# Sample attention with scaled probabilities and the cached values as the stationary operand

**Profile.** How to read it: one execution, slowest core, us unless ns; L and a number is a source line. 1 busy time by engine, 2 the same in 40 slices (tenths; PEclk the granted TensorE clock), 3 DMA queues, 4 the chain that set the end, 5 groups by cost and what they waited for, 6 DMA issues and landing times. The chain is left out here.

```text
span 2866.3 us, 39971 instructions
## 1 busy us (share of the span) xinstructions
PE 2603.8 (91%) x16468; PEld 2326.6 (81%) x16468; DVE 1359.8 (47%) x2369; ACT 992.7 (35%) x1691; POOL 632.3 (22%) x470
## 2 busy tenths in 40 slices
PE   2799999999998999986998989989299999999998
PEld 2799999988887799975776766658289999998886
DVE  6423333234543598986777723332523232333544
ACT  4333333333332323233666532221333333323332
POOL 5444333300001021831000000000633344320000
PEclk9899999999998999987999989999699999999999
DMA  2122122266542121213000334551011221227553
GB/s 88 41 82 78 61 78 72 88 229 218 209 142 64 49 95 63 78 51 120 23 31 30 111 105 167 178 190 45 22 61 63 91 78 61 78 68 264 187 205 145
DMA packets 153108, 294.26 MB, mean 103 GB/s; under 512 B 14032, under 2 KB 90456, under 8 KB 152928
## 3 DMA queue, kind: packets, MB, share of 16 engines
q1 hardware_dynamic: 146688, 268.12, 27.6%
q0 software_dynamic: 6240, 23.59, 2.2%
HBM read 237.26 MB, written 61.78 MB: 104 GB/s over the span
## 5 line engine op out<-in xcount | busy, mean ns | idle before, releaser
L720 DVE TENSOR_TENSOR f_dl<-f_raw_d,f_dh 128x2048 fp32r<-128x2048 f32 x66 | 151.3, 2293 | 274.1 <-ACT f_dh L568 274.1
L568 ACT ACTIVATE f_dh<-f_raw_d 128x2048 fp32r<-128x2048 f32 x66 | 126.5, 1916 | 321.6 <-PE f_pV L151 287.4
L149 PE MATMUL f_pX<-f_xop,f_g_shi 128*128 128x256 f32 (+1 forms) x528 | 159.4, 302 | 21.6 <-ACT f_gh L499 21.6
L499 ACT ACTIVATE f_gh<-f_pX 128x256 f32<-128x256 f32 (+1 forms) x132 | 54.1, 410 | 352.8 <-PE f_pX L151 352.7
L1897 PEld LDWEIGHTS t_po<-t_v,t_pT 128*128 128x128 f32 x1056 | 135.2, 194 | 33.8 <-DVE t_osb L1621 14.2
L150 PE MATMUL f_pX<-f_xop,f_g_shi 128*128 128x256 f32 (+1 forms) x528 | 158.5, 300 | 0.0
L151 PE MATMUL f_pX<-f_xop,f_g_slo 128*128 128x256 f32 (+1 forms) x528 | 158.4, 300 | 0.0
L1754 ACT ACTIVATE t_sc<-t_sc,t_small 128x640 f32<-128x640 f32 (+8 forms) x136 | 100.0, 735 | 165.8 <-DVE t_small L1682 130.2
L150 PE MATMUL f_pX<-f_xop,f_u_shi 128*128 128x256 f32 (+1 forms) x528 | 156.3, 296 | 0.0
L151 PE MATMUL f_pX<-f_xop,f_u_slo 128*128 128x256 f32 (+1 forms) x528 | 156.3, 296 | 0.0
L149 PE MATMUL f_pX<-f_xop,f_u_shi 128*128 128x256 f32 (+1 forms) x528 | 156.3, 296 | 0.0
(11 more groups left out here) (329 smaller groups left out, 8131.7 us busy)
## 6 DMA issues: line engine op xcount, KB each, us to landing
f_raw_d<-in_ffn_w_down SPq DMA_DIRECT2D x66, 1024.0 KB, 4.9
hid<-f_gh SPq DMA_DIRECT2D x22, 1152.0 KB, 8.8
f_raw_h<-hid SPq DMA_DIRECT2D x66, 384.0 KB, 5.5
f_g_raw<-in_ffn_w_gate SPq DMA_DIRECT2D x22, 1024.0 KB, 5.4
f_u_raw<-in_ffn_w_up SPq DMA_DIRECT2D x22, 1024.0 KB, 6.4
proj<-w_stage POOLq DMA_DIRECT2D x12, 1152.0 KB, 5.6
i_raw<-in_w_in SPq DMA_DIRECT2D x12, 1024.0 KB, 5.2
f_x<-in_x_prompt SPq DMA_DIRECT2D x16, 512.0 KB, 6.3
```

Of the source, the lines that this page charges most:

```text
L149: pe.matmul(out, a[0], b[0], start=first, stop=False, skip_group_check=goes_on)
L499: act.activation(dst, by_tile(pX[:, c, 0:N[c]]), ACT.Copy).then_inc(s_copy, 1)
L568: act.activation(d_hi[slot(q)][:], raw_d[slot(q)][:], ACT.Copy).then_inc(s_dhi, 1)
L720: dve.tensor_tensor(d_lo[slot(q)][:], raw_d[slot(q)][:], d_hi[slot(q)][:].bitcast(F32), ALU.subtract)
```

**Timings so far.**

| what | before |
|---|---|
| time, median of 3 (lowest to highest) | 2865.4 us (2864.28 to 2867.36) |
| the profiled execution's own time, and its span | 2869.77 us, 2866.3 us |
| TensorE busy over the span | 2603.8 us (91%) |
| VectorE, ScalarE busy | 1359.8 us (47%), 992.7 us (35%) |
| 1760 to 1800 us (sample items): TensorE, VectorE, ScalarE busy | 38.96, 13.27, 9.75 us of 40 |
| the same stretch: granted TensorE clock, DMA share | 1.00, 0.48 |
| 1640 to 1690 us (end of the prompt part): TensorE busy, clock | 42.42 us of 50, 0.93 |
| 1690 to 1720 us (entry into the sample items): TensorE busy, clock | 23.50 us of 30, 0.78 |
| turns of the output (L1845) between 1722 and 1894 us | 60 recorded, 9.2 us |

**Computes.**

```python
def _band_attn_sample(q, k_new, v_new, k_cache, v_cache, rel_bias):
    b, n, h, d = q.shape
    L = k_cache.shape[1]
    k = jnp.concatenate([k_cache, k_new], axis=1)
    v = jnp.concatenate([v_cache, v_new], axis=1)
    dist = (L + jnp.arange(n))[:, None] - jnp.arange(L + n)[None, :]
    sc = jnp.einsum('bqhd,bkhd->bhqk', q, k).astype(jnp.float32) * (d ** -0.5)
    sc = sc + _rel_bias(rel_bias, dist)[None]
    p = jax.nn.softmax(sc, axis=-1).astype(v.dtype)
    o = jnp.einsum('bhqk,bkhd->bqhd', p, v)
    return o.reshape(b, n, h * d)
```

**Patch.** A semaphore is added for the scaled probabilities. VectorE computes the reciprocal and multiplies the exponentials by it in the `turn` step, in place, and TensorE's turn waits for that. In the `value` step the cached values (128 keys x 128 columns, two heads) are the stationary operand, and the 32 columns of the turned probabilities of these two heads are the moving one: 4 pairs of heads x 5 blocks of keys. The result has output columns on partitions, so the turns of the output rows (`pe_rows`) and the scaled rows `osb` are gone from the sample part. `po` and `pm` take the results of even and odd items in turns, and the `out` step reads each head's 64x16 block from there.

```diff
--- before.py
+++ after.py
@@ -1434,6 +1434,7 @@
         s_bd = sem("block_queries")
         s_kc, s_vc = [sem(f"kc_loaded{i}") for i in range(2)], [sem(f"vc_loaded{i}") for i in range(2)]
         s_sr = sem("sample_rows_loaded")
+        s_nm = sem("sample_probabilities_scaled")
 
         heads, plan = attn_plan()
         NH = len(heads)
@@ -1607,10 +1608,10 @@
                     pool.wait_ge(s_bd, 3 * s + j + 1)
 
 
-        def diag(r):
-
-            a = pm[r * HD:(r + 1) * HD, 0:DEC_S]
-            return bass.AP(a.tensor, a.offset + r * DEC_S, [list(a.ap[0]), [P + 2 * DEC_S, HT], [1, DEC_S]])
+        def own_block(s, r):
+
+            a = (po, pm)[s % 2][r * HD:(r + 1) * HD, 0:P]
+            return a.rearrange("p (f c) -> p f c", c=2 * DEC_S)[:, :, r * DEC_S:(r + 1) * DEC_S]
 
         def dve_out(dve, key, n):
 
@@ -1724,6 +1725,10 @@
                     dve.wait_ge(s_mx, g + 1)
                     dve.tensor_scalar(small[:, 1, g % 4:g % 4 + 1], small[:, 0, g % 4:g % 4 + 1], -1.0, None, ALU.mult).then_inc(s_sc, 1)
                 elif e == "turn":
+                    dve.wait_ge(s_p, g + 1)
+                    dve.reciprocal(rec[:, n % 2, 0:1], sums[:, 0, s % H:s % H + 1]).then_inc(s_rc, 1)
+                    dve.wait_ge(s_rc, n + 1)
+                    dve.tensor_scalar(sc_of(g, 0, KS), sc_of(g, 0, KS), rec[:, n % 2, 0:1], None, ALU.mult).then_inc(s_nm, 1)
                     for j, u in enumerate(punits[s]):
                         if by_dve[u]:
                             dve.wait_ge(s_t, u + 1)
@@ -1732,20 +1737,13 @@
                                 dve.tensor_copy(pT[:, s % 2, 0:PAST], pt[u % 2][:]).then_inc(s_pt[1], 1)
                             else:
                                 dve.tensor_copy(pT[0:DEC_S, s % 2, PAST:PAST + P], pt[u % 2][0:DEC_S, 0:P]).then_inc(s_pt[1], 1)
-                elif e == "value":
-                    dve.wait_ge(s_o, g + 1)
-                    dve.reciprocal(rec[:, n % 2, 0:1], sums[:, 0, s % H:s % H + 1]).then_inc(s_rc, 1)
-                    dve.wait_ge(s_rc, n + 1)
-                    if s >= 2:
-                        dve.wait_ge(s_mf, misc[("so", s - 2)] + 1)
-                    dve.tensor_scalar(osb[:, n % 2, :], po[:], rec[:, n % 2, 0:1], None, ALU.mult).then_inc(s_os, 1)
-                else:
+                elif e == "out":
                     m = misc[("so", s)]
                     dve.wait_ge(s_ma, m + 1)
                     cs = slice(SEQ + b * DEC_S, SEQ + (b + 1) * DEC_S)
                     fs = slice(x * HT, (x + 1) * HT)
                     for r in range(2):
-                        i = dve.tensor_tensor(oT_lo[r * HD:(r + 1) * HD, fs, cs], diag(r),
+                        i = dve.tensor_tensor(oT_lo[r * HD:(r + 1) * HD, fs, cs], own_block(s, r),
                                               oT_hi[r * HD:(r + 1) * HD, fs, cs].bitcast(F32), ALU.subtract)
                     i.then_inc(s_ml, 1)
 
@@ -1820,10 +1818,10 @@
                             else:
                                 act.activation(pT[0:DEC_S, s % 2, PAST:PAST + P], pt[u % 2][0:DEC_S, 0:P], ACT.Copy).then_inc(s_pt[0], 1)
                 elif e == "out":
-                    act.wait_ge(s_mf, misc[("so", s)] + 1)
+                    act.wait_ge(s_o, g + 1)
                     cs = slice(SEQ + b * DEC_S, SEQ + (b + 1) * DEC_S)
                     for r in range(2):
-                        i = act.activation(oT_hi[r * HD:(r + 1) * HD, x * HT:(x + 1) * HT, cs], diag(r), ACT.Copy)
+                        i = act.activation(oT_hi[r * HD:(r + 1) * HD, x * HT:(x + 1) * HT, cs], own_block(s, r), ACT.Copy)
                     i.then_inc(s_ma, 1)
 
 
@@ -1935,22 +1933,31 @@
                                              selb[:, SELB_AT[NP] + c0:SELB_AT[NP] + c1], start=False, stop=True)
                     last.then_inc(s_s, 1)
                 elif e == "turn":
-                    pe.wait_ge(s_p, g + 1)
+                    pe.wait_ge(s_nm, s + 1)
                     u = punits[s][0]
                     pe_turn(pe, u, [(pt[u % 2][:, k * P:(k + 1) * P], sc_of(g, k * P, (k + 1) * P)) for k in range(PAST // P)])
                     u = punits[s][1]
                     pe_turn(pe, u, [(pt[u % 2][0:DEC_S, 0:P], sc_of(g, PAST, KS))])
                 elif e == "value":
-                    pe.wait_ge(s_os, NTT + s)
+                    if s >= 2:
+                        pe.wait_ge(s_ma, misc[("so", s - 2)] + 1)
+                        pe.wait_ge(s_ml, lo_n[("so", s - 2)])
+                    elif s:
+                        pe.wait_ge(s_ma, misc[("so", 0)])
+                    else:
+                        pe.wait_ge(s_os, NTT)
                     pe.wait_ge(s_vc[s % 2], 32 * (s // 2 + 1))
                     for u in punits[s]:
                         wait_turned(pe, u)
-                    for k in range(PAST // P):
-                        pe.matmul(po[:], pT[:, s % 2, k * P:(k + 1) * P], vc[s % 2][:, k, :], start=k == 0, stop=False)
-                    pe.matmul(po[:], pT[0:DEC_S, s % 2, PAST:PAST + P], vn[s % 2][:], start=False, stop=True).then_inc(s_o, 1)
-                else:
-                    pe.wait_ge(s_os, NTT + s + 1)
-                    pe_rows(pe, ("so", s), osb[:, (NTT + s) % 2, :])
+                    out, w = (po, pm)[s % 2], 2 * DEC_S
+                    for f in range(HT):
+                        fs = slice(f * P, (f + 1) * P)
+                        for k in range(PAST // P):
+                            pe.matmul(out[:, f * w:(f + 1) * w], vc[s % 2][:, k, fs], pT[:, s % 2, k * P + f * w:k * P + (f + 1) * w],
+                                      start=k == 0, stop=False)
+                        last = pe.matmul(out[:, f * w:(f + 1) * w], vn[s % 2][:, fs], pT[0:DEC_S, s % 2, PAST + f * w:PAST + (f + 1) * w],
+                                         start=False, stop=True)
+                    last.then_inc(s_o, 1)
 
 
 def wo_phase(nc, at, x_sb, x_mid, x_two, w_out, T, xhT, st, ident, g_next):
```

**Effect.** Run time went up by 2.8%.

The changed kernel takes 2943.65 us (median of 4 runs, 2941.95 to 2948.49) against 2865.64 us before (also of 4): a ratio of 1.0275, 95% interval 1.0257 to 1.0292. It is 78 us slower.

The account below looks back on a forecast made before the run. TensorE was taken to bound the sample stage. From 2865.4 us, +22 for VectorE's order, +3 for the value product and -3 for the shorter end chain gave 2887 us, 2874 to 2900 in 8 of 10 cases.

Parts of the forecast that it names:

- The bound: Sample stage: TensorE was said to bound it, working 38.96 of 40 us, about 11.7 us for each of 16 items.
- VectorE's order: Turn step: reciprocal and scaling behind key copies and subtraction start the scores 1.6 us later in 14 items, +22 us.
- The value product: Sample items: forty passes of 32 columns at 128 ns, 5.1 us, up to 0.4 more an item; 0 to +6 us.
- The output turns: Sample stage: removing these turns, 9.2 us in all, falls into the wait for the scaling and gives nothing back.
- The shorter chain at the end: End of the sample stage: without the output turns the chain is shorter and saves about 3 us.
- The clock: TensorE's clock may fall in the new waits; named as a risk above the sum, with no size given.

**Why the prediction was wrong.**

The prediction was slower, 2887 us, 2874 to 2900. The kernel became slower, but by 78 us and not by 22. Point by point, each with what measured it:

- **The bound.** TensorE was said to bound the sample items. That held: what its work and its waits grew by shows in the pitch of the items, 16.79 us against 11.98.
- **VectorE's order (predicted +22 us): the mechanism holds, and the size an item does too, in part by luck.** The scaling stands behind the key copies and the output's subtraction, and TensorE waits 1.88 us an item for it in the changed kernel. Put alone into the kernel before, this order cost 31 us (2895.8 against 2865.14 us). In the profiled executions it was 26 us: 21 in the 13 items between the third and the last, whose pitch grew by 1.6 us as predicted, and 5 ahead of them and behind. The 5 us between 26 and 31 are no more than the runs of the kernel before differ by (2864.2 to 2869.9 us). The luck: the scaling took 0.50 us and not 0.75, but in that run VectorE also idled 0.22 us for ScalarE's copy ahead of the subtraction, which the prediction had left out. The new scaling reads from SBUF, the one that gave the 0.75 us read from PSUM. The Trainium skill ("VectorE: DVE Perf Modes", "The perf-mode tier table") gives a float32 scaling from SBUF twice the base rate; the trace agrees in direction, with 496 ns for 528 columns from SBUF against 750 ns for 512 from PSUM.
- **The value product (predicted 0 to +6 us, at 128 ns a pass): too small.** At the full clock ten passes of 32 columns took 1.34 us (successive pairs of heads start at 1791.02 and 1792.36 us in the changed kernel), 134 ns a pass, so forty take 5.4 us against 4.58 us before: about +0.8 us an item, 13 us in all. The passes on the 16 new keys were no cheaper than those on 128 cached ones, 165 ns (two in 0.33 us) against 126 (eight in 1.01).
- **The output turns (removal predicted to drown in the wait): they never were on the path.** With the wait taken out and 128 columns in each pass, which put the clock at 1.00, the stretch from the first key turn to the first score pass was still 3.53 us, as before, without the output turns. The turn of the probabilities needs a buffer that ScalarE frees, and the output turns had filled the gap until then.
- **The shorter chain at the end (predicted -3 us): of the right size, as far as one execution each can tell.** The last value product ended 75.8 us later than before, the span 73.9, so 1.9 us were saved; runs of one kernel differ by more than that.
- **The clock (named as a risk above the sum, from the new waits; priced at nothing): this is the step that failed.** The clock fell to a mean of 0.75, and it was the short passes and not, in the main, the waits that brought it down, as shown below. Of the 56 us by which the sum fell short, about 29 are the clock's, 10 the value product's own length, and 9 the new order's; the other 8 are not separated.

The main cause of the outcome is the new form of the value product: forty passes of 32 columns, which take longer than the ten they replace and leave TensorE at half its clock. Their length is hardly one of columns: four times the columns made a pass 12% longer (150 against 134 ns), and the weight loads are busy 2.84 of 3.00 us among them (eight loads 0.97 us, their eight passes 1.08). With the wait taken out (the scaling right behind the exponential), this form alone kept the kernel at 2907.4 us, 42 us over before. The wait alone, put into the kernel before, cost 31 us against the runs beside it (2895.8 against 2865.14). Together they make 73 of the 78 us. The remaining 5 fit that the wait and the key turns ahead of it are spent at the low clock when both are there; they were not measured by themselves.

Of the 42 us, some 13 are the product's own length at the full clock (0.8 us x 16). That leaves about 29 for the clock, an estimate by difference. A second pair of runs gives the same: with the wait out, widening the passes to 128 columns brought the clock to 1.00 and the time from 2907.4 to 2885.6 us, 22 less, although sixteen products became longer by 0.54 us each, 9 us in all; that is about 30 us for the clock. In the changed kernel the clock fell from 1.00 (2.4 GHz) to 0.50 (1.2 GHz) during the value product, with TensorE recorded busy for 3.00 of 3.00 us, and the mean from 1720 to 1960 us was 0.75 against 0.98 before. Each of the 14 falls from 1725 to 1950 us began in the second half of a value product or within 0.5 us of its end, ahead of the wait. Without the wait the clock still fell in the value product or within 0.7 us of its end, to 0.50 for the key turns and 0.84 in the mean from 1800 to 1840 us, with TensorE busy 39.54 of 40. That the short passes do it was shown by widening them: with 128 columns streamed in each and the wait kept, the clock was 0.96 from 1760 to 1800 us, against 0.71 in the changed kernel, and the time 2916.8 us, 27 less, although each product is 0.54 us longer (5.91 against 5.37 us). With the wait out and 128 columns in each pass, at 2885.6 us, the 20.5 us that remain over before are forty passes of 128 columns, 5.91 us an item, against ten of 512, 4.58 (1.33 x 16 = 21). With the wait alone, on passes of 512 columns, the clock was 1.00 too (1760 to 1920 us).

One thing stays open: with the wait there, passes of 128 columns did not hold the clock fully (0.92 to 0.96 from 1720 to 1920 us). Its six falls in the 13 items came just behind the wait and none in a value product, and with the wait out there were none (1.00 from 1720 to 1880 us), so the wait has a part in them. Why it lowers the clock there, and not in the kernel with passes of 512 columns, is not shown by any run here.

The Trainium skill ("TensorE: Matmul & The Clock Gate", "What's actually happening") puts it that "the default state is throttled, and activity releases the throttle", with 1.2 and 2.4 GHz as the two levels. The two levels are those of the rows here. But in the trace a TensorE recorded as busy for 3.00 of 3.00 us was not enough for the full clock while its passes had 32 columns.

**What to carry to other kernels.**

Before exchanging the operands of a matmul so that fewer columns stream, count the passes and price each by its weight load: forty passes of 32 columns took 5.4 us where ten of 512 took 4.6, for a quarter of the columns. Then look at the granted clock by stretch and not at the busy share, since the short passes ran at a busy share of 100% and left the following work at half the clock. Put an elementwise step that moves ahead of a turn right behind its producer in the engine's order, not at the head of the step that needs it: here that gave 36 us back (2943.65 to 2907.39). Work that looks removable may fill a wait for a buffer: the stretch from the first key turn to the score was 3.53 us with the output turns and without them.

**What the runs showed of the hardware.**

- TensorE's granted clock fell from 1.00 to 0.50 while it was recorded busy for 3.00 of 3.00 us, in a run of weight loads and passes of 32 columns; with passes of 128 columns and the same number of weight loads it stayed at 1.00 where no wait followed.
- A pass with its own 128x128 float32 weights took 134 ns with 32 columns and 150 ns with 128 (ten passes in 1.34 and 1.50 us): four times the columns for 12% more time.
- An idle time of 1.76 us in each item of 13.47 to 13.7 us left the clock at 1.00 from 1760 to 1920 us, where the products of an item had passes of 264 and 512 columns. With 1.88 us of idle time and passes of 264 and 128 columns the clock was 0.92 to 0.96, and it fell behind the idle time and not inside a value product.
